# Hymba-style layer on eight cores: a head of three key tiles, memory values in 512-column products, and some transposes issued later

**Profile.** One profiled execution on the slowest core, in us unless ns is written; L12 is line 12 of the kernel. 1 busy time (PEld: TensorE's weight loads), 2 busy tenths in 40 slices (PEclk: granted clock), 3 DMA queues, 4 the chain that ended last, 5 costly groups with the idle time before them and its releaser, 6 DMA issues.

```text
span 591.5 us, 8251 instructions; the slowest of 8 cores (589.4 to 591.5 us)
## 1 busy us (share of the span) xinstructions
PE 582.3 (98%) x3268; PEld 507.9 (86%) x3268; DVE 380.6 (64%) x554; ACT 309.3 (52%) x507; POOL 36.2 (6%) x83
## 2 busy tenths in 40 slices
PE   8999999999999999999999999999999999999996
PEld 7888898888788888899988999988888888888884
DVE  4775953845656578687865866656775755655634
ACT  5676741453565435767664755545645535435322
POOL 0004010001010100000002010000000000000001
PEclk9899999999999999999999999999999999999999
DMA  7998326222323242123558494552566465465301
GB/s 229 334 298 243 108 75 145 96 76 77 106 87 106 76 148 71 65 80 142 175 196 271 144 284 143 137 183 72 177 247 218 142 220 208 142 227 200 143 0 72
DMA packets 28534, 91.12 MB, mean 154 GB/s; under 512 B 7984, under 2 KB 9008, under 8 KB 21712
## 3 DMA queue, kind: packets, MB, share of 16 engines
q1 hardware_dynamic: 28496, 90.60, 46.5%
HBM read 89.54 MB, written 1.05 MB: 153 GB/s over the span
## 4 chain that ended last, share of the span: by engine, by line
PE 95%; DMA 1%; DVE 1%; SPq 1%; ACT 0%; issue 0%; DVEq 0%; POOLq 0%; POOL 0%; ACTq 0%
PE banks L156 23%; PE banks L158 23%; PE banks L157 23%; PE banks L1835 9%; PE banks L1837 5%; PE banks L1559 4%; PE banks L1549 2%; PE banks L1539 2%; PE banks L1540 2%; DMA keys_raw<-in_w_in 1%; PE banks L1516 1%; PE banks L1694 1%; PE banks L1779 0%; SPq L473 0%; SPq L476 0%
## 5 line engine op out<-in xcount | busy, mean ns | idle before, releaser
L1300 DVE TENSOR_TENSOR ring_lo<-raws,ring_hi 128x2048 fp32r<-128x2048 f32 x52 | 117.6, 2288 | 33.5 <-ACT ring_hi L776 33.5
L156 PE MATMUL banks<-w_lo,x_hi 128*128 128x512 f32 x256 | 101.9, 398 | 1.9 <-DVE w_lo L1021 1.9
L158 PE MATMUL banks<-w_hi,x_lo 128*128 128x512 f32 x256 | 100.6, 393 | 0.0
L776 ACT ACTIVATE ring_hi<-raws 128x2048 fp32r<-128x2048 f32 x52 | 98.0, 1915 | 5.1 <-DMA raws<-in_stream 2.9
L157 PE MATMUL banks<-w_hi,x_hi 128*128 128x512 f32 x256 | 100.3, 392 | 0.0
L1835 PE MATMUL banks<-hT,ring_hi 128*128 128x512 f32 x240 | 60.0, 391 | 0.0
L156 PEld LDWEIGHTS banks<-w_lo,x_hi 128*128 128x128 f32 x256 | 48.6, 190 | 11.9 <-issue 2.2
L158 PEld LDWEIGHTS banks<-w_hi,x_lo 128*128 128x128 f32 x256 | 48.3, 189 | 10.3
L157 PEld LDWEIGHTS banks<-w_hi,x_hi 128*128 128x128 f32 x256 | 48.6, 190 | 9.7
L1835 PEld LDWEIGHTS banks<-hT,ring_hi 128*128 128x128 f32 x240 | 44.0, 188 | 8.4
L156 PE MATMUL banks<-ring_lo,act_hi 128*128 128x512 f32 x128 | 50.0, 391 | 0.0
(11 more groups left out here) (225 smaller groups left out, 1204.4 us busy)
## 6 DMA issues: line engine op xcount, KB each, us to landing
raws<-in_stream SPq DMA_DIRECT2D x52, 1024.0 KB, 6.6
x_row<-in_x SPq DMA_DIRECT2D x16, 512.0 KB, 5.8
x_raw<-in_xT SPq DMA_DIRECT2D x14, 512.0 KB, 5.0
keys_raw<-in_w_in SPq DMA_DIRECT2D x12, 512.0 KB, 9.0
keys_raw<-in_w_in SPq DMA_DIRECT2D x8, 256.0 KB, 7.2
own_raw<-in_own_xT SPq DMA_DIRECT2D x4, 288.0 KB, 12.3
x_raw<-in_xT SPq DMA_DIRECT2D x4, 256.0 KB, 4.9
own_rows<-in_own_x SPq DMA_DIRECT2D x1, 1024.0 KB, 9.4
```

The source lines that it names most:

```text
L156: pe.matmul(out, w_hi, x_lo, start=start, stop=False)
L158: return pe.matmul(out, w_lo, x_hi, start=False, stop=stop)
L776: act.activation(ring_hi[ring_slot(j)], raws[raw_slot(j)], ACT.Copy).then_inc(ring_hi_done, 1)
L1300: dve.tensor_tensor(ring_lo[ring_slot(j)], raws[raw_slot(j)], f32(ring_hi[ring_slot(j)]), ALU.subtract).then_inc(ring_lo_done, 1)
```

**Starting point.**

| What | Value |
|---|---|
| Median of three runs | 594.41 us |
| Profiled execution, its own time | 593.24 us |
| Span of its slowest core in the trace | 591.5 us |
| Spans of all cores | 589.4 to 591.5 us |
| TensorE matmul (PE) busy | 582.3 us, 98% |
| VectorE (DVE) busy | 380.6 us, 64% |
| ScalarE (ACT) busy | 309.3 us, 52% |
| Chain that ended last | PE 95%, DMA 1%, DVE 1% |
| PE waits up to 60 us into the span | 1.9 us for `w_lo` (DVE), 1.0 us at the start |
| Granted TensorE clock, 16 to 24 us | 0.81 |
| DMA share, 16 to 40 us | 0.98 to 1.02 |

**Reference program.**

```python
h = _rmsnorm(x, norm_mix_pre[l])
proj = h @ w_in[l]
q = proj[..., :ATTN_WIDTH].reshape(B, S, DIFF_HEADS, 2, DIFF_HEAD_DIM)
k = proj[..., ATTN_WIDTH:2 * ATTN_WIDTH].reshape(B, S, DIFF_HEADS, 2, DIFF_HEAD_DIM)
v = proj[..., 2 * ATTN_WIDTH:3 * ATTN_WIDTH].reshape(B, S, DIFF_HEADS, DIFF_V_DIM)
q = _rope(q, cos, sin)
k = _rope(k, cos, sin)
...
o_attn = _diff_attention(q, k, v, lam)
...
mixed = jnp.concatenate([o_attn, o_pool], axis=-1) @ w_out[l]
x = x + _rmsnorm(mixed, norm_mix_post[l])
h = _rmsnorm(x, norm_cross_pre[l])
m = _rmsnorm(mem, norm_mem[l])
cq = (h @ w_cq[l]).reshape(B, S, CROSS_HEADS, CROSS_HEAD_DIM)
ckv = (m @ w_ckv[l]).reshape(B, MEM_LEN, 2, CROSS_HEADS, CROSS_HEAD_DIM)
ck, cv = ckv[:, :, 0], ckv[:, :, 1]
cs = jnp.einsum('bshd,bmhd->bhsm', cq.astype(jnp.float32), ck.astype(jnp.float32)) * (CROSS_HEAD_DIM ** -0.5)
cp = jax.nn.softmax(cs, axis=-1)
co = jnp.einsum('bhsm,bmhd->bshd', cp, cv.astype(jnp.float32)).reshape(B, S, D).astype(x.dtype)
```

**Patch.** There are three edits. The head takes the keys of tiles 0, 1 and 2 together: two steps of tiles 0 and 1, the same two steps of tile 2, then each step for three tiles. Tile 2 gets buffers and a bank of its own, its two halves of x (256 KB each) are loaded among the weight blocks, the opening run of dummy matmuls has 18 rounds in place of 20, the transposes of the rotated keys of tile 1 come after the values of tile 2, and the load of `own_rows`, whose space `x_raw_2` shares, waits for the values of tile 2. The memory values accumulate 512 columns at a time over the same four weight loads, repacked on the host; each unit now holds half of the contraction for half of the columns, and the copies out of PSUM go by row tile. In the gaps, a transpose that has no value product ahead of it is issued after the scores. The hunks left out hold the semaphores, the semaphore arithmetic and VectorE's side of the same orders.

```diff
@@ -101,14 +101,15 @@
 VALUE_STEPS = [(h, r, n) for r in range(2) for h in range(HEADS) for n in range(CHUNKS[r])]
 VS = {step: n for n, step in enumerate(VALUE_STEPS)}
 A_STEPS = VS[0, 1, 0]
-WARM_UP = 20
+WARM_UP = 18
+HEAD = 3
 TAIL = TILES - 3
 FIRST_GAP = 8
 
 
 def x_half(t, n):
 
-    return 2 * n + t + 1 if t < 2 else 2 * t + n + 1
+    return HEAD * n + t + 1 if t < HEAD else 2 * t + n + 1
 
 
 def first_chunk(i):
@@ -219,6 +220,7 @@
         v_all = place("v_all", VALUES, 0, TILES, AW)
         x_raw = place("x_raw", SIDE, 0, KD, P)
         x_raw_1 = place("x_raw_1", VALUES, 0, KD, P)
+        x_raw_2 = place("x_raw_2", SIDE, 9728, KD, P)
         x_at = (2048, 4096, 7680)
         x_hi = [place(f"x_hi{b}", SIDE, at, KD, P, dtype=F32R) for b, at in enumerate(x_at)]
         x_lo = [place(f"x_lo{b}", SIDE, at + 1024, KD, P, dtype=F32R) for b, at in enumerate(x_at)]
...
@@ -397,10 +399,10 @@
         SPREAD_BANK = 7
 
         def k_bank(t):
-            return {1: 5, TILES - 2: 3, TILES - 1: 4}.get(t, 0)
+            return {1: 5, 2: 3, TILES - 2: 3, TILES - 1: 4}.get(t, 0)
 
         def x_buffer(t):
-            return 2 if t == TILES - 1 else t % 2
+            return 2 if t in (HEAD - 1, TILES - 1) else t % 2
 
         def v_bank(t):
             return 4 if t == 1 else 1
@@ -408,8 +410,9 @@
 
 
         WIDE_BANK = {"mix": (0, 4), "co": (6, 0), "down": (2, 4)}
-        TALL_BANK = {"ck": (2, 2, 2, 0), "cv": (6, 7, 4, 5), "cq": (4, 5, 6, 7)}
+        TALL_BANK = {"ck": (2, 2, 2, 0), "cq": (4, 5, 6, 7)}
         UP_BANKS = (0, 6)
+        CV_BANK = ((6, 7), (4, 5))
         XT_BANK = (((2, 3), (0, 1)), ((2, 3), (4, 5, 6, 7, 3)))
         XT_SIZES = (((4, 4), (4, 4)), ((4, 4), (1, 1, 2, 2, 2)))
         OT_BANK = (2, 3)
...
@@ -469,8 +472,7 @@
 
                 def half_load(t, n):
                     ks = X_HALVES[n]
-                    landed = (x_raw_1_in if t else x_raw_in) if n else x_half_in[t]
-                    sp.dma_start(raw_rows(t)[:, ks], a["xT"][t][n]).then_inc(landed, 16)
+                    sp.dma_start(raw_rows(t)[:, ks], a["xT"][t][n]).then_inc(x_half_in[t][n], 16)
 
                 def first_w_load(k):
                     sp.dma_start(w_raw[W_K][:, k], a["w_in"][W_K][k]).then_inc(first_w_in[k], 16)
@@ -493,16 +495,20 @@
                 half_load(0, 0)
                 sp.dma_start(gain_mix_pre[:], a["norm_mix_pre"]).then_inc(gain_in, 16)
                 half_load(1, 0)
-                for k in range(1, KD // 2):
-                    first_w_load(k)
+                first_w_load(1)
+                half_load(2, 0)
+                first_w_load(2)
+                first_w_load(3)
                 half_load(0, 1)
                 half_load(1, 1)
-                for k in range(KD // 2, KD):
+                first_w_load(4)
+                half_load(2, 1)
+                for k in range(5, KD):
                     first_w_load(k)
                 w_load(W_V)
                 row_load(("key", 0))
                 table_load(0)
-                tile_load(2)
+                tile_load(3)
                 for n in range(4):
                     ks = slice(2 * n, 2 * n + 2)
                     sp.dma_start(own_raw[:, ks], a["own_xT"][:, ks]).then_inc(own_in[n], 16)
@@ -515,7 +521,7 @@
                 w_load(W_Q)
                 row_load(("key", 2))
                 table_load(2)
-                tile_load(3)
+                sp.wait_ge(v_mm, HEAD)
                 sp.dma_start(own_rows[:, 0:2], a["own_x"].rearrange("(t p) n -> p t n", p=P)).then_inc(own_rows_in, 16)
                 sp.dma_start(own_rows[:2 * HALO, 2], a["halo_x"]).then_inc(own_rows_in, 16)
                 row_load(("key", 3))
...
@@ -778,18 +784,22 @@
 
                 act.wait_ge(const_done, 1)
                 act.activation(minus_half[:], ones[:, :HEADS], ACT.Copy, scale=-0.5).then_inc(const_done, 1)
-                act.wait_ge(x_half_in[0], 16)
-                x_split_half(0, 0)
+                def x_head_half(t, n):
+                    act.wait_ge(x_half_in[t][n], 16)
+                    x_split_half(t, n)
+
+                x_head_half(0, 0)
                 act.wait_ge(gain_in, 16)
                 w_split(W_K, (0,))
-                act.wait_ge(x_half_in[1], 16)
-                x_split_half(1, 0)
-                w_split(W_K, range(1, KD // 2))
-                act.wait_ge(x_raw_in, 16)
-                x_split_half(0, 1)
-                act.wait_ge(x_raw_1_in, 16)
-                x_split_half(1, 1)
-                w_split(W_K, range(KD // 2, KD))
+                x_head_half(1, 0)
+                w_split(W_K, (1,))
+                x_head_half(2, 0)
+                w_split(W_K, (2, 3))
+                x_head_half(0, 1)
+                x_head_half(1, 1)
+                w_split(W_K, (4,))
+                x_head_half(2, 1)
+                w_split(W_K, (5, 6, 7))
                 w_split(W_V)
                 row_square(("key", 0))
                 for t in range(TAIL):
...
@@ -933,10 +942,13 @@
                                                   scale=gain[:, k:k + 1])
                         done.then_inc(hT_hi_done, 1)
 
-                def cv_high(n):
-                    act.wait_ge(step_mm, AT["cv", n] + 1)
-                    act.activation(cv_hi[:, :, n * CHD:(n + 1) * CHD], tall_bank("cv", n).rearrange("p (m c) -> p m c", m=MT),
-                                   ACT.Copy).then_inc(cv_hi_done, 1)
+                def cv_high(half, m):
+                    if m == 0:
+                        act.wait_ge(cv_mm, half + 1)
+                    else:
+                        act.wait_ge(step_mm, AT["cv", 2 * half + 1] + 1)
+                    act.activation(cv_hi[:, m, half * BANK:(half + 1) * BANK], ps[:, CV_BANK[half][m]], ACT.Copy
+                                   ).then_inc(cv_hi_done, 1)
 
                 def pT_high(r):
                     for j in range(2):
@@ -949,12 +961,12 @@
                 split(9)
                 z_square("mix_z", 1, "mix", 0, z_mix)
                 split(10)
-                cv_high(0)
                 for r in range(2):
                     hT_high(0, r, gain_cross_pre)
                 split(11)
                 split(12)
-                cv_high(1)
+                cv_high(0, 0)
+                cv_high(0, 1)
                 x_squares("mix_x", 0, z_mix)
                 split(13)
                 for h in range(CH):
@@ -969,11 +981,11 @@
                                        ps[:, 2 * r + h // 2, h % 2 * MEM:(h % 2 + 1) * MEM], ACT.Exp,
                                        bias=cross_shift[:, r, h:h + 1], scale=rstd[:, stat:stat + 1],
                                        accum_out=cross_sum[:, r, h:h + 1]).then_inc(cross_exp, 1)
-                cv_high(2)
                 pT_high(0)
+                cv_high(1, 0)
                 pT_high(1)
+                cv_high(1, 1)
                 split(18)
-                cv_high(3)
                 for n in range(4):
                     act.wait_ge(coT_mm, n + 1)
                     act.activation(coT_hi[:, 2 * n:2 * n + 2], ps[:, COT_BANK[n]], ACT.Copy).then_inc(coT_hi_done, 1)
...
@@ -1220,7 +1236,7 @@
                         diagonal(diag[:, 0], STAT["own", 0])
                         diagonal(diag[:, 1], STAT["own", 1])
                         diagonal(diag[:2 * HALO, 2, :2 * HALO], STAT["own", 2], 2 * HALO)
-                    if 1 <= t:
+                    if HEAD <= t + 1:
                         x_low(t + 1)
                     if t == U_AFTER + 1:
                         u_scale()
...
@@ -1479,7 +1495,7 @@
 
                 def vals(t, ks=range(KD)):
                     if t > 1:
-                        pe.wait_ge(v_copied, t)
+                        pe.wait_ge(v_copied, t - 1 if t == 2 else t)
                     project(t, W_V, v_bank(t), v_mm, ks)
 
                 def queries():
@@ -1564,33 +1580,37 @@
                     row, moved, used = gap_after(t, what)
                     if used:
                         values(used)
-                    if moved:
+                    if moved and used:
                         transpose(moved)
                     if row:
                         scores(row)
+                    if moved and not used:
+                        transpose(moved)
 
 
                 pe.wait_ge(const_done, 1)
                 for _ in range(WARM_UP):
                     pe.matmul(ps[:, SPREAD_BANK, :P], ones[:], ones[:], start=True, stop=True)
 
-                for k in range(KD):
-                    for t in range(2):
-                        project(t, W_K, k_bank(t), k_mm, (k,))
+                for t, k in ([(t, k) for k in range(2) for t in range(2)] + [(2, k) for k in range(2)]
+                             + [(t, k) for k in range(2, KD) for t in range(HEAD)]):
+                    project(t, W_K, k_bank(t), k_mm, (k,))
                 for t in range(TAIL):
-                    if t > 1:
+                    if t >= HEAD:
```

(56 more changed lines are left out.)

**After the run.** Run time went down by 0.56%.

| | before | with the change |
|---|---|---|
| First runs, median | 594.63 us (594.39 to 595.36, 4 runs) | 590.93 us (590.74 to 592.11, 4 runs) |
| First runs, ratio | | 0.9944 (0.9924 to 0.9965) |
| First runs, profiled run: median span of the 8 cores | 590.3 us | 588.1 us |
| Repeat, median | 593.61 us (592.73 to 595.52, 19 runs) | 592.49 us (591.99 to 594.29, 4 runs) |
| Repeat, ratio | | 0.9985 (0.9966 to 1.0003) |

The metric is the slowest of 8 cores, and it moved by 3.7 us in the first runs and by about 1 us in the repeat, whose interval includes no change. The median core moved by 2.2 us in both. In some runs, whatever the kernel, two or more cores had a mean granted clock of about 0.95 or less, and these runs are left out of the times and ratios, and the cores of that half of the chip out of the median spans and counts by core.

What follows compares the result with a forecast made beforehand. TensorE was taken to bound the kernel almost everywhere. Head 2.4, memory values 1.2 and transposes 0.5, less 0.3 lost at ScalarE, summed to 3.8 us gained, so 590.6 us, range 588.6 to 592.6 us.

Steps and rivals of the forecast that it cites:

- What bounds the kernel: Whole kernel: TensorE, busy for 98% of the span and 95% of the chain that ended last; only its work and holes count.
- The opening: Head: keys of tile 2 cover TensorE's hole and two fewer dummy rounds start products earlier; 2.4 of some 4 us gained.
- the earlier first product: Head: two dummy rounds fewer let the products start up to 0.6 us earlier.
- the hole at the fifth weight block: Head: TensorE stands 1.85 us at 12.9 us for VectorE's split of step 4's weight block; 2.7 us of tile 2's keys cover it.
- 0.3 us lost for queries that come sooner: Queries: the later load of own_rows and the earlier queries take slack from ScalarE, 0.3 us lost.
- the delay by the added loads: Head: 256 to 512 KB more ahead of the later weight blocks delays them by 0.9 to 1.7 us at about 300 GB/s.
- The low clock: Head, 15.66 to 19.04 us: eight matmuls start 0.42 us apart against 0.227 us at full clock, costing another 1.6 us.
- The 512-column memory values: Memory values: 96 matmuls of 512 columns replace 192 of 256, 21.8 against 23.0 us, 1.2 us gained; copies have slack.
- The transposes: Attention gaps: transposes behind the scores let other work cover the single 0.5 us wait for the combined scores, 0.5 us gained.
- The way to slower that the forecast named: Opening and queries: delayed weight blocks open a longer hole and queries wait, some 4 us over the gain; about 596 us, slower 0.03.

**Why the prediction was right in its time and wrong about its head.**

The prediction was 590.6 us (588.6 to 592.6 us). The first four runs gave 590.93 us where before took 594.63 us, and a repeat 592.49 us where before took 593.61 us. The main cause of the gain, on every core, is two small savings of TensorE's own time: the memory values in 512-column products, 1.1 us, and the first attention transposes behind the scores, 0.75 us. The head of three key tiles, which the forecast had as the largest part, gave 0.2 to 0.65 us on the median core, since a new wait at the queries took back most of what the opening gained.

- **What bounds the kernel: right.** TensorE is busy for 98% of the span with and without the change. In the traces of both kernels each stretch behind the query products has the same length on all 8 cores to within about 0.2 us, and only the two savings of TensorE's time shorten it.
- **The opening, forecast at 2.4 us gained: 1.5 us in the median of the cores.** By the transposes just ahead of the queries TensorE was that much earlier (they start at 41.7 us, so the queries could start at 42.0 us, against 43.55 us before). Of this 0.56 us is the earlier first product, for which the forecast had up to 0.6 us. The keys of tile 2 did cover the hole at the fifth weight block, near 15 us, which stood on five of eight cores before and on none after. But the waits at 8 to 11 us grew, mostly for the low part of x, so that all waits of the opening together only went from 1.1 to 0.8 us in the median. The forecast read its hole on the slowest core, where it was longest (1.85 us, from 13.2 us on and not from 12.9 us).
- **The step that failed: 0.3 us lost for queries that come sooner.** They came 1.25 us late in the median and 2.0 us late on one core (a wait of 1.8 us and the restart behind it); on one core of the repeat the wait was 2.8 us. Two things met. TensorE was ready 1.5 us sooner. And VectorE came to the split of the query weights 2.4 us later, at 42.4 us in the median against 40.0 us: tile 2's x, 512 KB, stands ahead of the row loads of tiles 0 and 1 for their norms, and these landed 2.2 and 2.4 us later. (The rows of tile 1 landed at 31.4 to 32.6 us in the median of all four traces with a two-tile head, and at 33.8 to 34.4 us in the four with three tiles.) On the slowest core VectorE stood 6.9 us for the norm of tile 1, and then did the rotation, the key split and the 2.8 us of the low part of the own rows before it came to the query weights at 43.3 us. The forecast priced the delay by the added loads (0.9 to 1.7 us) for the weight blocks alone, and looked for the loss at ScalarE and at the later load of the own rows; it was the row loads and what VectorE had queued behind them. With the split of the own rows moved ahead into that idle time on both engines the hole closed: the queries started at 41.94 us, the median core took 586.9 us in place of 588.2 us, and the kernel took 589.75 us. No run moved the row loads, so how the wait divides between the two is not measured.
- **The low clock, forecast as 1.6 us that the covered hole would spare: only on some cores.** In the trace of before it stood on one core of eight, the one whose rows were read. In the repeat the changed kernel has the same thing behind the hole at the queries: a 2.83 us wait, then products 0.43 us apart for about 3 us. Cores with a mean clock of 0.996 or less were 15 of 120 in the kernels with the three-tile head and 18 of 544 in those with the two-tile head. They were 0 of 64 once the hole at the queries was closed, but also 0 of 64 in the runs with only the 512-column memory values and 0 of 32 in the first runs of the changed kernel, so the rate varies from one set of runs to the next. In the repeat such cores took 590.5 us in the median and the others 588.3 us, and they were the slowest core in three of the four runs of the changed kernel. This accounts for part of the difference between 3.7 us and about 1 us in the metric. Before's own time differs too, 594.63 us against 593.61 us, and why stays open.
- **The 512-column memory values, forecast at 1.2 us: right.** 1.10 us in the trace of the change, 1.12 us with that edit alone, which took a ratio of 0.9972 (0.9954 to 0.9991). No wait came up behind the copies out of PSUM, as forecast. The traces show starts 0.120 and 0.227 us apart for 256 and 512 columns. The Trainium skill, "TensorE: Matmul & The Clock Gate", section "Back-to-back issue gap", lists 262 and 518 cycles between isolated products of these widths, at 2.4 GHz 0.109 and 0.216 us; an estimate by them is 192 x 0.109 - 96 x 0.216 = 0.2 us. The traces have some 0.011 us more for each product whatever its width, and for the 96 products saved an estimate is another 1.1 us. The measurement decides.
- **The transposes, forecast at 0.5 us: right mechanism, under-sized.** The wait was 0.52 to 0.55 us, but the stretch became 0.75 us shorter with that edit alone, as the starts around the wait had been further apart too: 0.90 us from the product ahead of it in place of 0.23 us, and 0.42 us in place of 0.35 us behind it.
- **The way to slower that the forecast named**, a longer hole in the opening and a wait at the queries together worth more than the gain, was half there. The wait at the queries came. A longer hole in the opening did not, though one core had a wait as long as the old one (1.87 us, for the low part of x).

The agreement of the time is partly luck. The head with its cost was forecast at 2.4 - 0.3 = 2.1 us and gave 0.2 to 0.65 us on the median core. There the whole change is worth 2.2 us and not 3.8 us. In the first runs the slowest core, which is the metric, gained 1.5 us more than the median core; in the repeat it gained 1.1 us less.

**What to carry to other kernels.**

When a head is widened so that TensorE finds work sooner, two things close in on the consumer that comes next: it moves up, and every load behind the added ones moves back, also those that feed only a norm. Follow its operand back through each producing engine to the last load, and move what is ready into the idle time first. A term read on the slowest core can be a thing of that core alone; look at the same rows on the other cores before it goes into the sum. And where the metric is the slowest of several cores, stage distances on all cores place a gain of a microsecond that the runs' scatter hides.

**What the runs showed of the hardware that was not expected.**

- A single hole can be enough for the low clock, and not every hole brings it. The core of before with a wait of 1.85 us had eight products at about 0.42 us behind it. The two cores of the changed kernel with a mean clock of 0.994 had the low clock behind the queries' hole, after waits of 2.83 and 1.89 us, and two cores of kernels with the two-tile head had it after waits of 1.91 and 2.05 us. But a core with a wait of 2.60 us at the queries, in the same execution as the first two, kept the full clock, and so did one with 1.87 us in the opening. The Trainium skill, "TensorE: Matmul & The Clock Gate", section "What's actually happening", has two clock states, idle at 1.2 GHz and busy at 2.4 GHz; the traces agree, with 0.43 and 0.227 us for the same product.
- In the trace of before all differences between cores arise in the first 56 us, where the DMA share is 0.7 to 1.0. Behind them the distance from the last query product to the last matmul is 529.5 to 529.6 us on every core.
